# Rotation inside both input projections, dilated attention read by residue in a three-deep pipeline, and cache rows copied during the first feed-forward

**Trace summary.** One profiled execution on the slowest core, in us unless ns is written; L12 is line 12 of the kernel. 1 busy time (PEld: TensorE's weight loads), 2 busy tenths in 40 slices (PEclk: granted clock), 3 DMA queues, 4 the chain that ended last, 5 costly groups with the idle time before them and its releaser, 6 DMA issues. The chain is left out here.

```text
span 5571.9 us, 71854 instructions
## 1 busy us (share of the span) xinstructions
PE 4083.8 (73%) x24308; PEld 3762.5 (68%) x24308; DVE 1780.2 (32%) x4191; ACT 1027.4 (18%) x2254; POOL 1418.1 (25%) x992
## 2 busy tenths in 40 slices
PE   5998054445507999996925657888888458799998
PEld 4997043345406999995825656777777237799998
DVE  1001322143352222222031115556666232222224
ACT  2000033301121111111001113334444110111111
POOL 4332300010004444444230002222111002644441
PEclk7999555555658999998966765579999678899999
DMA  3222511241151111111872121100000321111111
GB/s 124 85 91 75 184 53 53 82 191 35 61 170 36 57 45 45 45 38 39 284 240 61 60 54 27 25 22 22 20 20 17 100 83 39 53 45 45 45 45 46
DMA packets 358869, 398.91 MB, mean 72 GB/s; under 512 B 114760, under 2 KB 316008, under 8 KB 355756
## 3 DMA queue, kind: packets, MB, share of 16 engines
q1 hardware_dynamic: 311936, 266.55, 15.5%
q10 hardware_dynamic: 33260, 78.31, 4.4%
q0 software_dynamic: 13552, 52.52, 2.8%
HBM read 331.39 MB, written 134.15 MB: 84 GB/s over the span
## 5 line engine op out<-in xcount | busy, mean ns | idle before, releaser
L486 PE MATMUL ffn_hid_psH<-ffn_x_hi,ffn_hid_w_hi 128*128 128x352 f32 x2112 | 683.3, 324 | 59.7 <-POOLq L441 59.7
L488 PE MATMUL ffn_hid_psH<-ffn_x_hi,ffn_hid_w_lo 128*128 128x352 f32 x2112 | 680.0, 322 | 0.0
L487 PE MATMUL ffn_hid_psH<-ffn_x_lo,ffn_hid_w_hi 128*128 128x352 f32 x2112 | 679.4, 322 | 0.0
L486 PEld LDWEIGHTS ffn_hid_psH<-ffn_x_hi,ffn_hid_w_hi 128*128 128x128 f32 x2112 | 397.5, 188 | 60.6 <-issue 60.6
L487 PEld LDWEIGHTS ffn_hid_psH<-ffn_x_lo,ffn_hid_w_hi 128*128 128x128 f32 x2112 | 398.8, 189 | 0.0
L488 PEld LDWEIGHTS ffn_hid_psH<-ffn_x_hi,ffn_hid_w_lo 128*128 128x128 f32 x2112 | 397.9, 188 | 0.0
L2004 PE MATMUL nsa_p_psO<-nsa_p_vrow,nsa_p_pT 128*128 128x64 f32 x2112 | 334.5, 307 | 42.4 <-ACTq L1911 35.6
L2004 PEld LDWEIGHTS nsa_p_psO<-nsa_p_vrow,nsa_p_pT 128*128 128x128 f32 x2112 | 301.3, 218 | 92.9 <-ACTq L1911 75.0
L545 DVE TENSOR_TENSOR hT<-ffn_hid_psD,hT 128x352 f32<-128x352 f32 x528 | 276.9, 525 | 230.0 <-PE ffn_hid_psD L505 230.0
L504 PE MATMUL ffn_hid_psD<-ffn_hid_h_lo,ffn_hid_d_hi 128*128 128x352 f32 x1056 | 340.6, 323 | 0.0
L505 PE MATMUL ffn_hid_psD<-ffn_hid_h_hi,ffn_hid_d_lo 128*128 128x352 f32 x1056 | 340.6, 323 | 0.0
(11 more groups left out here) (508 smaller groups left out, 8372.1 us busy)
## 6 DMA issues: line engine op xcount, KB each, us to landing
out<-in_cache_a_kv ACTq DMA_DIRECT2D x8, 4088.0 KB
ffn_hid_raw<-in_w_ffn_gate SPq DMA_DIRECT2D x44, 512.0 KB, 4.5
ffn_hid_raw<-in_w_ffn_up SPq DMA_DIRECT2D x44, 512.0 KB, 5.7
ffn_hid_raw<-in_w_ffn_down SPq DMA_DIRECT2D x44, 512.0 KB, 3.7
z_ab<-ab_in_o SPq DMA_DIRECT2D x90, 218.0 KB, 2.0
ab_in_raw<-in_w_in_ab POOLq DMA_DIRECT2D x20, 872.0 KB, 5.2
dil_s_kv<-in_cache_a_kv SPq DMA_DIRECT2D x16, 1024.0 KB, 31.0
cmp_pg<-in_cache_c_cmp_kv SPq DMA_DIRECT2D x128, 128.0 KB, 2.0
```

The source lines that it names most:

```text
L486: nc.tensor.matmul(psH[:, g, m, 0:N], hi, x_hi[:, k, cols(g)], start=(k == 0), stop=False)
L487: nc.tensor.matmul(psH[:, g, m, 0:N], hi, x_lo[:, k, cols(g)], start=False, stop=False)
L488: last = nc.tensor.matmul(psH[:, g, m, 0:N], lo, x_hi[:, k, cols(g)], start=False, stop=(k == KD - 1))
```

**Old kernel.**

| | before |
|---|---|
| median of 3 runs | 5569.19 us (5558.75 to 5570.67) |
| profiled execution | 5574.27 us, span 5571.9 us |
| mean granted clock of TensorE | 0.797 of full |
| TensorE matmul busy | 4083.8 us (73%) |
| VectorE / ScalarE / GpSimd busy | 1780.2 / 1027.4 / 1418.1 us |
| DMA | 398.91 MB, mean 72 GB/s |

**Computes.**

```python
def rope(x, pos):
    ...
    x1, x2 = xf[..., :half], xf[..., half:]
    return jnp.concatenate([x1 * cos - x2 * sin, x2 * cos + x1 * sin], axis=-1).astype(x.dtype)

def dilated_prompt(q, k, v, window, dil):
    ...
    def sub(x):
        ...
        x = x.reshape(B, M, dil, H, dh).transpose(0, 2, 1, 3, 4)
        return x.reshape(B, dil, NB, BLK_A, H, dh)
    ...
    qb = sub(q)
    kk, vv = band(sub(k)), band(sub(v))
    s = ein('bgnqhd,bgnkhd->bgnhqk', qb, kk) * (dh ** -0.5)
    ...
    s = jnp.where(mask, s, -jnp.inf)
    m = jnp.max(s, axis=-1, keepdims=True)
    p = jnp.exp(s - m)
    l = jnp.sum(p, axis=-1, keepdims=True)
    o = ein('bgnhqk,bgnkhd->bgnhqd', p, vv) / l
    lse = (m + jnp.log(l))[..., 0]

def ab_project(hn, w_in, b_if, pos):
    z = hn @ w_in
    ...
    return (rope(grp(qa), pos), rope(grp(ka), pos), grp(va), ...)

def ab_sample(...):
    ...
        ext = jnp.concatenate([buf.astype(new.dtype), new], axis=1)
        ...
        bufs.append(ext[:, T:])
```

**Modification.** The three blocks `rope`, the two copies by residue and back, and the block that copies new rows are gone. `project_in` takes a list of column chunks, each with the columns that are kept raw and those that VectorE rotates, from PSUM (first projection) or from ScalarE's copy (second), before the store. `dilated_prompt` reads q, k and v by residue straight from the projection's tensors, eight tiles ahead, turns a tile's own keys only and keeps the tile before, adds the mask by a matmul with the identity, leaves the earlier block out where there is none, gets the row sum as a 65th column of the product, and stores unnormalised results and row maxima by residue; `merge_heads` weighs by them. ScalarE issues the small copies inside `dilated_prompt` and `compress`. The cache rows are copied within the first feed-forward, one sequence in each of its first eight pairs.

```diff
--- before.py
+++ after.py
+def project_in(nc, tag, xT, lo, w, z, qk, chunks, cos, sin):
...
+                for q, (c, t) in enumerate(units):
+                    at, n, keep, _, _, _ = chunks[c]
+                    if keep:
+                        r = raw_before[q]
+                        act.wait_ge(summed, q + 1)
...
+                        nc.scalar.activation(raw[:, r % RAW, 0:n], ps[:, q % BANKS, 0:n], ACT.Copy).then_inc(raw_done, 1)
...
+                for q, (c, t) in enumerate(units):
+                    at, n, _, c0, h, _ = chunks[c]
+                    if h:
+                        r = rot_before[q]
+                        of = raw[:, raw_before[q] % RAW] if chunks[c][2] else ps[:, q % BANKS]
+                        x = of[:, c0:c0 + h * DA].rearrange("p (h a d) -> p h a d", a=2, d=DA // 2)
+                        spread = lambda k: cs[:, t, k].rearrange("p (a d) -> p a d", a=2).unsqueeze(1).to_broadcast([P, h, 2, DA // 2])
...
+                        v.tensor_tensor(to, x, spread(0), ALU.mult)
+                        for a in range(2):
+                            v.tensor_tensor(half(turn[:, r % 2, 0:h], a), half(x, 1 - a), half(spread(1), a), ALU.mult)
+                        v.drain()
+                        v.tensor_tensor(to, to, turn[:, r % 2, 0:h], ALU.add).then_inc(rot_done, 1)
...
+                alone = PAIRS
+                if meanwhile is not None:
+                    alone = PAIRS - DEC_B
+                    with act.Fori(0, DEC_B) as i:
+                        meanwhile(act, i)
+                        pair(i)
+                with act.Fori(PAIRS - alone, PAIRS) as i:
+                    pair(i)
...
-def rope(nc, tag, z, segs, cos, sin, out):
...
-    TF = GA * PT
+def dilated_prompt(nc, tag, qk, z, masks, causal, ident, outs, fills, also, also_done):
...
+    RING = 8
+    tiles = [(g, f) for g in range(GA) for f in range(PT)]
+    TF = len(tiles)
+    has_prev = lambda n: (tiles[n][1] > 0, tiles[n][1] % 2 == 1, False)[tiles[n][0]]
...
+    def rows(ap, n):
+        g, f = tiles[n]
+        by = ap[0:SEQ].rearrange("(m r) c -> r m c", r=DIL[g][1])
+        if g == 0:
+            return [(slice(0, P), by[0, f * P:(f + 1) * P])]
+        if g == 1:
+            return [(slice(0, P), by[f // 2, f % 2 * P:f % 2 * P + P])]
+        return [(slice(k * P // 2, (k + 1) * P // 2), by[2 * f + k]) for k in range(2)]
...
+        x, v1 = sb("x", [P, RING, 2, AW]), sb("v1", [P, RING, HA, V1])
...
+        qkT = sb("qkT", [P, 3, 4, P])
+        p_ = sb("p", [P, 2, 2, 2, 2 * P])
+        mx, nm = sb("mx", [P, 4, 2, 2]), sb("nm", [P, 4, 2, 2])
+        pT = sb("pT", [P, 2, 2, HA, P])
+        ot = sb("ot", [P, 3, HA, V1 + 1])
+        psT, psS = pb("psT", [P, 4, P]), pb("psS", [P, 2, 2, 2, 2 * P])
+        psP, psO = pb("psP", [P, 2, HA, P]), pb("psO", [P, HA, P])
...
+                for n, (g, f) in enumerate(tiles):
+                    r = n % RING
+                    if n >= RING:
+                        sp.wait_ge(o_done, n - RING + 2)
+                    c = slice(g * AW, (g + 1) * AW)
+                    for part, src in rows(qk[:, c], n):
+                        sp.dma_start(x[part, r, 0], src).then_inc(loaded[r], 16)
+                    for part, src in rows(qk[:, QA + g * AW:QA + (g + 1) * AW], n):
+                        sp.dma_start(x[part, r, 1], src).then_inc(loaded[r], 16)
+                    for part, src in rows(z[:, OFF_VA + g * AW:OFF_VA + (g + 1) * AW], n):
+                        sp.dma_start(v1[part, r, :, 0:DA], src.rearrange("t (h d) -> t h d", d=DA)).then_inc(loaded[r], 16)
...
+                    for part, to in rows(outs[g], n):
+                        pool.dma_start(to, ot[part, n % 3].rearrange("p h e -> p (h e)")).then_inc(stored[n % 3], 16)
...
+                def score(n):
+                    g, j = tiles[n][0], n % 2
+                    pe.wait_ge(copied, n + 1)
+                    if n >= 2:
+                        pe.wait_ge(p_ready, n - 1)
+                    c = slice(0 if has_prev(n) else P, 2 * P)
+                    mask = pairs[:] if g == 2 else banded[:, c]
+                    for a in range(2):
+                        M(psS[:, j, a, :, c], one[:], mask.unsqueeze(1).to_broadcast([P, 2, c.stop - c.start]), start=True, stop=False)
+                    pieces = [(n, 1)] + ([(n - 1, 0)] if has_prev(n) else [])
+                    for of, at in pieces:
+                        c = slice(at * P, (at + 1) * P)
+                        for b in range(2):
+                            for a in range(2):
+                                r = slice(a * DA, (a + 1) * DA)
+                                last = M(psS[:, j, a, b, c], qkT[r, n % 3, b], qkT[r, of % 3, 2 + b], start=False, stop=(b == 1 and (of, at) == pieces[-1]))
+                    last.then_inc(scored, 1)
...
+                pe.wait_ge(masks_ready, 1)
+                turn(0)
+                for n in range(TF + 2):
+                    if n < TF:
+                        score(n)
+                    if n + 1 < TF:
+                        turn(n + 1)
+                    if 1 <= n <= TF:
+                        turn_p(n - 1)
+                    if n >= 2:
+                        product(n - 2)
...
+                for dst, src in fills:
+                    act.dma_start(dst, src).then_inc(filled, 16)
+                for dst, src in also:
+                    act.dma_start(dst, src).then_inc(also_done, 16)
+                copy_turned(0)
+                for n in range(TF + 2):
+                    if 1 <= n <= TF:
+                        exponentials(n - 1)
+                    if n + 1 < TF:
+                        copy_turned(n + 1)
+                    if 1 <= n <= TF and has_prev(n - 1):
+                        copy_prev(n - 1)
+                act.wait_ge(filled, 16 * len(fills))
...
+                def maxima(n):
+                    dve.wait_ge(scored, n + 1)
+                    c = slice(0 if has_prev(n) else P, 2 * P)
+                    v.reduce_max(mx[:, n % 4], psS[:, n % 2, :, :, c], AX.X)
+                    v.drain()
+                    v.tensor_scalar_mul(nm[:, n % 4], mx[:, n % 4], -SC).then_inc(max_ready, 1)
...
+                for n in range(TF + 2):
+                    if n < TF:
+                        maxima(n)
+                    if 1 <= n <= TF:
+                        copy_own(n - 1)
+                    if n >= 2:
+                        results(n - 2)
...
+        def keep_rows(eng, b):
+            for to, of, n in keep:
+                eng.dma_start(to[bass.ds(b, 1), 0:n - DEC_T], of[bass.ds(b, 1), DEC_T:n]).then_inc(kept, 16)
...
-            project_in(nc, "ab_in", hi[:], lo[:], i["w_in_ab"][0], z_ab, 436)
-        rope(nc, "rope_a", z_ab, ((0, 2 * GA * HA),), c["cos"], c["sin"], qk_ab)
...
+            chunks = [(OFF_QB + 386 * n, 386, 1, 0, 0, 0) for n in range(4)]
+            chunks += [(at, 512, 0, 0, 8, at) for at in (0, 512, 1024)]
+            chunks += [(OFF_VA, 512, 1, 0, 0, 0), (OFF_VA + 512, 256, 1, 0, 0, 0), (OFF_OG, 512, 1, 0, 0, 0)]
+            project_in(nc, "ab_in", hi[:], lo[:], i["w_in_ab"][0], z_ab, qk_ab, chunks, c["cos"], c["sin"])
...
-        copy_rows(nc, "regroup", moves, final, kept)
-        dilated_prompt(nc, "dil_p", q_res, kv_res, c["mask_a"], k["ident"], o_res)
+            moves.append((o_dil[g][pad], c["unit"]))
+        dilated_prompt(nc, "dil_p", qk_ab, z_ab, c["mask_a"], k["causal"], k["ident"], o_dil, moves, final, kept)
...
-        copy_rows(nc, "ungroup", [(o_dil[g][pro].rearrange("(m r) c -> r m c", r=dil),
-                                   o_res[g * SEQ:(g + 1) * SEQ].rearrange("(r m) c -> r m c", r=dil)) for g, (_, dil) in enumerate(DIL)])
...
-        feed_forward("ffn0", 0)
+        feed_forward("ffn0", 0, keep_rows)
...
-            project_in(nc, "c_in", hi[:], lo[:], i["w_in_c"][0], z_c, N_C, meanwhile=keep_rows)
-        rope(nc, "rope_c", z_c, ((0, HC), (OFF_SEL, KVH), (OFF_WIN, KVH)), c["cos"], c["sin"], qk_c)
+            chunks = [(0, 384, 1, 0, 6, 0), (384, 384, 1, 0, 6, 384), (768, 384, 1, 0, 4, 768), (1152, 384, 1, OFF_SEL - 1152, KVH, CQ),
+                      (OFF_WIN, IN_C - OFF_WIN, 1, 0, KVH, CQ + KVW)]
+            project_in(nc, "c_in", hi[:], lo[:], i["w_in_c"][0], z_c, qk_c, chunks, c["cos"], c["sin"])
...
-        copy_rows(nc, "new_rows", moves, final_c, kept)
...
-                     i["cmp_pe"][0], k["ident"], KC, KP, VC)
+                     i["cmp_pe"][0], k["ident"], KC, KP, VC, moves, final_c, kept)
```

More of the change, by code:

```diff
@@ L236, in _, with rotated_by @@
                                                 x_hi[:, 2 * m:2 * m + 2, at:at + n].bitcast(F32), ALU.subtract).then_inc(lo_done, 1)
[L239 to L245, removed]
-    w_v = w.rearrange("(k p) n -> p k n", p=P)
-    credit = BANKS // 2
-    copies = lambda i, q: i * (per // 2) + q // 2 + 1
+def project_in(nc, tag, xT, lo, w, z, qk, chunks, cos, sin):
+    BANKS, HALF, RAW, ROT = 8, KD // 2, 3, 3
```

(221 more changed lines are left out.)

224 lines of the change are left out of this document (64 added, 160 removed).

**Outcome.** Run time went down by 10.5%.

The changed kernel takes 4986.89 us in the median of 4 runs (4975.58 to 4992.99) against 5569.93 us before, a ratio of 0.8952 with a 95% interval of 0.8928 to 0.8975.

A forecast was written before the change was run, and what follows sets the result against it. Single-file stages, not busy engines, were taken to hold the core around the change. Gains of 130 + 215 + 28 + 40 + 65 + 15 less 25 summed to 468 us: predicted 5100 us, range 5015 to 5185.

The forecast's parts named there:

- the copy back: Idle stretch near 1550 us: the copy back by residue goes, gaining 28 us.
- waiting would leave the dilated stage: Dilated stage: eight loaded tiles and three in flight end TensorE's waits in turn; 205 instead of 420 us, 215 gained.
- TensorE's own work would then set its length: Dilated stage: TensorE becomes the limit, 9 us for 11 tiles with an earlier block, about 5.5 without, so 170 us.
- start and end: Dilated stage: 35 us beside TensorE's 170, since ScalarE issues sixteen copies before its first piece.
- counted as 24 tiles, 420 us: Dilated stage before the change: 17.6 us a tile, TensorE working 8.8 of it; 420 us, to become 205.
- The stretch without rotation and without copies by residue: First projection's end to the dilated stage's first loads: rotation and copies by residue go, removing 130 us.
- 40 for stores that queue behind the cache copies: Second projection: without cache copies ahead of its stores it ends about 40 us earlier.
- 65 for rotation: Behind the second projection: removing rotation, whose last tile lies in the stretch ending at 2920 us, gives 65 us.
- 15 for the new rows: Behind rotation: copies of new rows count for 15 us, the rest being issued by ScalarE inside the next stage.
- The charge for moving the copies into the feed-forward: First feed-forward, sharing with the cache copies: 25 us charged for late weights and ScalarE's issuing.
- The strongest way to a slower kernel: Cache copies starve feed-forward weights in every pair and dilated tiles still run singly: about 5600 us; slower given 0.02.

**Why the forecast fell short.**

The main cause of the 583 us (589 between the two profiled executions) is the dilated attention, which fell by 306 us, from 441 to 135 between its first load and the next stage's first product: TensorE hardly waits there any more, and its clock is 1.00 where it was 0.53. Another 268 us come from stretches in which the core had single-file work: 138 between the first projection and that load, 24 for the copy back, 112 from the second projection to the next block's first page, less 6 in the first feed-forward.

The prediction said that waiting would leave the dilated stage and that TensorE's own work would then set its length, 170 us and 35 us more for start and end. The first half is right. The size of TensorE's work was the step that failed: it was taken from the trace before, where TensorE worked at a granted clock of 0.53, near its 1.2 GHz level, and the price was carried into a stage that hardly waits. There the clock is 1.00, the 2.4 GHz level, from 553 us to the end of the tiles, and the work takes 94 us. That the work itself was priced well enough is shown by the changed kernel with its tiles taken one after another: the same 844 TensorE records take 183 us at a clock of 0.50. So this one term is 76 us of the miss, 170 less 94: the clock takes 89 us off, and 13 us had been priced too low. The rest is small: 21 us because the stage before was counted as 24 tiles, 420 us, and its ends were left out, against 6 us by which start and end took longer than the 35 allowed (41, which is 135 less 94).

Single file, with everything else of the change kept, made the stage 315 us from its first piece turned on, against 129 with three tiles in flight and 435 before. So on the way over single file 120 us of the gain come with the rest, and 186 us with the order, 89 as clock (183 less 94) and 97 as waits that are gone. The old order was neither of the two, as it took one tile's first half and the second half of the tile before in turn, so the split would come out otherwise from there. What makes up the 120 us was not tried piece by piece. The trace before has 129 us of waits for loads inside the stage and 16 us of waits for exponentials that ScalarE began late, behind loads of its function tables; in single file the first tile alone waits for its loads, 9.4 us, and a table is loaded once instead of 48 times, but each tile waits longer for its own exponentials, 64 us in all. That TensorE's own activity can lift the clock without the new order is shown by the single file with 19 unused matmuls of 512 columns added in every tile, in all three places where TensorE waits: the clock rose to 1.00 and the program took 5098 us instead of 5159, although TensorE was given 456 matmuls more. Not every filling does it. With 25 matmuls of 62 columns added in each tile, in two of the three places, the clock stayed at 0.52 and the program took 5215 us, though apart from the first tile only some 0.7 us of waiting was left in a tile. So what exactly about TensorE's work raised the clock stays open. The Trainium skill, in "TensorE: Matmul & The Clock Gate" under "HAM oscillation — how this bites in real kernels", describes a kernel that falls back to the half rate at every pause for a load. The changed kernel with five tiles loaded ahead instead of eight agrees: with 19 waits for loads, of 2.9 us on average, the clock went from 0.85 to 0.50, and the program took 5083 us.

The other terms came out near what was said, but for the feed-forward's. The stretch without rotation and without copies by residue gave 138 us where 130 were said. From the second projection on, 120 us were said in three parts (40 for stores that queue behind the cache copies, 65 for rotation, 15 for the new rows) and 112 measured; no run splits the 112. The copy back gave 24 where 28 were said. The charge for moving the copies into the feed-forward was 25 us and the price is 6, since TensorE stays busy 772 of 780 us there. With these copies put back into the new projection alone the kernel took 5060 us, 73 more. That is more than the 40 us that the prediction counted for them in the old projection, which no run measured by itself. There part of their cost came behind the last product, which ended at 2819 us while the loads for rotation began at 2848. Without the copies the projection with rotation in it runs almost without a wait, TensorE being busy 184 of 187 us.

The prompt's attention in the second layer was 8.8 us shorter, though nothing in it was changed. It took 1009 us before, 1001 after and 984 to 999 in the five experiments, which leave it alone as well: it moves by 17 us among kernels that have the change, and whether the change has a part in its being shorter in all of them stays open. Of the first projection's 6.6 us no part was tried.

The strongest way to a slower kernel, cache copies that starve the feed-forward and tiles that still run one after another, did not come near: the first cost 6 us, and with tiles one after another the kernel took 5159 us.

**What to carry to other kernels.**

Work of TensorE that is priced from a stage full of waits carries the price of the lower clock with it; where a change takes the pauses away, look at the granted clock beside the busy time and price the work at both levels, since the same records took 183 and 94 us here. A deeper order and loads further ahead go together: with either one cut back the stage was 231 or 315 us instead of 129. Large copies that nothing waits for are better placed beside work that does not wait for stores than beside a stage whose evictions do: here the same copies cost 6 us in the feed-forward and 72 in the projection (256 less 184).

**What was not expected of the hardware.**

Adding work to a stage made it faster: with the dilated tiles taken one after another, 456 unused matmuls took the stage from 315 to 244 us and the program from 5159 to 5098 us, as the clock rose from 0.50 to 1.00. And a stage can look busy in the records and still be granted the lower clock: with 25 narrow matmuls added in each tile, records covered 297 of 332 us and the clock was 0.52; with the 456 wide ones instead, they covered 176 of 180 us and it was 1.00.
